# An encoder block: token tiles kept one by one, norms queued a group ahead, w_out read directly

**Profile.** The page is one execution under the profiler, slowest core; times in us unless marked ns, Lnnn a source line. Parts: engine busy times, 40 slices in busy tenths (PEclk is TensorE's granted clock), DMA queues, the critical chain, the costliest instruction groups (busy, mean ns, idle before and its releaser), DMA issues.

```text
span 3071.3 us, 39620 instructions; the slowest of 8 cores (3063.2 to 3071.3 us)
## 1 busy us (share of the span) xinstructions
PE 2907.2 (95%) x15184; PEld 1439.9 (47%) x15184; DVE 825.7 (27%) x1498; ACT 656.6 (21%) x1276; POOL 139.7 (5%) x251
## 2 busy tenths in 40 slices
PE   4668899999999999999999999999999999999997
PEld 3334556565655444444444444444444444444443
DVE  1353544444446554000000000000000011221212
ACT  2633235353435433000000000000010000000000
POOL 0001000000000000000000000000000000000010
PEclk8889999999999999999999999999999999999999
DMA  9566486646265579656353353453531484959582
GB/s 187 175 120 120 100 147 116 130 91 132 60 119 170 180 229 202 124 102 107 72 92 77 74 98 76 75 102 67 86 79 48 162 274 160 326 173 315 176 257 107
DMA packets 82346, 422.97 MB, mean 138 GB/s; under 512 B 10000, under 2 KB 18320, under 8 KB 40976
## 3 DMA queue, kind: packets, MB, share of 16 engines
q0 software_dynamic: 35792, 244.86, 39.6%
q1 hardware_dynamic: 46368, 175.58, 17.1%
HBM read 499.57 MB, written 96.47 MB: 194 GB/s over the span
## 4 chain that ended last, share of the span: by engine, by line
PE 82%; DVE 7%; DMA 3%; issue 3%; ACT 2%; another core or an unknown queue 2%; DVEq 0%; SPq 0%; ACTq 0%; POOL 0%; POOLq 0%
PE ps L1289 40%; PE ps L1395 19%; PE ps L629 11%; PE ps L1121 3%; PE ps L742 3%; PE ps L350 2%; PE ps L1406 1%; DMA arena<-x 1%; DMA arena<-cs 1%; DVE arena L1175 1%; DVE arena L661 1%; PE ps L866 1%; DMA arena<-wsc 1%; PE ps L801 1%
## 5 line engine op out<-in xcount | busy, mean ns | idle before, releaser
L1289 PE MATMUL ps<-arena 128*128 128x512 bf16 x5632 | 1218.8, 379 | 0.9 <-ACT arena L382 0.9
L1289 PEld LDWEIGHTS ps<-arena 128*128 128x128 bf16 x5632 | 549.6, 98 | 663.0 <-issue 2.9
L1395 PE MATMUL ps<-arena 128*128 128x512 bf16 x2640 | 570.0, 379 | 0.0
L629 PE MATMUL ps<-arena 128*128 128x512 bf16 x2048 | 477.8, 389 | 20.6 <-ACT arena L477 16.6
L1295 DVE TENSOR_TENSOR arena<-ps,arena 128x512 bf16<-128x512 f32 x176 | 121.7, 691 | 1111.2 <-PE ps L1289 1098.5
L1395 PEld LDWEIGHTS ps<-arena 128*128 128x128 bf16 x2640 | 258.3, 98 | 311.5
L1293 ACT ACTIVATE arena<-ps 128x512 f32<-128x512 f32 x176 | 105.1, 597 | 1074.7 <-PE ps L1289 1074.0
L629 PEld LDWEIGHTS ps<-arena 128*128 128x128 bf16 x2048 | 199.5, 100 | 252.4 <-issue 46.5
L1121 PE MATMUL ps<-arena 128*128 128x512 bf16 x1024 | 229.7, 381 | 0.8 <-DMA arena<-wsc 0.8
L1349 DVE TENSOR_TENSOR arena<-ps,arena 128x512 f32<-128x512 f32 x64 | 43.9, 686 | 416.6 <-PE ps L1395 401.8
L1353 ACT ACTIVATE arena<-arena 128x512 bf16<-128x512 f32 x64 | 40.3, 630 | 533.7 <-DVE arena L1351 531.5
(11 more groups left out here) (110 smaller groups left out, 1509.1 us busy)
## 6 DMA issues: line engine op xcount, KB each, us to landing
arena<-wsc POOLq DMA_DIRECT2D x83, 1024.0 KB, 6.8
arena<-w_ada POOLq DMA_DIRECT2D x48, 1024.0 KB, 11.9
arena<-x SPq DMA_DIRECT2D x32, 1024.0 KB, 10.2
arena<-w_gate POOLq DMA_DIRECT2D x22, 1024.0 KB, 11.2
arena<-w_up POOLq DMA_DIRECT2D x22, 1024.0 KB, 14.7
actd<-arena SPq DMA_DIRECT2D x88, 256.0 KB, 4.5
arena<-w_in POOLq DMA_DIRECT2D x20, 1024.0 KB, 16.4
wsc<-w_down POOLq DMA_DIRECT2D x20, 1024.0 KB, 21.3
```

What stands on the lines that cost most here:

```text
L629: ins = e.matmul(PS[bank][:, :], lhsT=slab[:, kc, fc * 128:(fc + 1) * 128], rhs=hT[:, kc, tt * 512:(tt + 1) * 512], start=(kc == 0), stop= ...
L1289: ins = e.matmul(PS[bank][:, :].rearrange("p (a b) -> p a b", b=128), lhsT=slab[:, kc, jj * 128:(jj + 1) * 128], rhs=h2T[tt][:, :, kc, :], ...
L1395: ins = e.matmul(PS[bo + m][:, :], lhsT=chv[:, a, m * 128:(m + 1) * 128], rhs=slab[:, a, :], start=(j == 0), stop=(j == NFC - 1))
```

**Timings so far.**

| | before |
|---|---|
| median of 3 runs | 3073.96 us |
| profiled execution, slowest core | 3072.88 us, span 3071.3 us |
| TensorE busy | 2907.2 us (95%) |
| VectorE, ScalarE busy | 825.7 us (27%), 656.6 us (21%) |
| TensorE busy from 115 to 154 us | 28.83 of 39.00 us |
| TensorE busy from 192 to 230 us | 20.33 of 38.00 us |
| TensorE's wait for w_out's bf16 copy (wsc) at the projection | 0.8 us, once |
| idle of the second norm's evictions on ScalarE (L1172), released by the h2 store | 37.6 us |

**Task.**

```python
mod = silu(c) @ w_ada + b_ada                      # 6 vectors of 2048: sh1, sc1, g1, sh2, sc2, g2
h = rmsnorm(x, norm1_g) * (1 + sc1) + sh1
proj = h @ w_in                                    # columns: pool 1024 | q | k | v | g, 1024 each
pooled = window means (2/4/8/16) minus token       # 4 groups of 256 channels, then pool_w, pool_scale
ret = bidirectional retention(q, k, v)             # 4 heads of 256, chunks of 128, rotary q and k
ret_out = silu(g) * head_rmsnorm(ret)
x = x + g1 * (concat(pool_out, ret_out) @ w_out)
h2 = rmsnorm(x, norm2_g) * (1 + sc2) + sh2
x = x + g2 * ((silu(h2 @ w_gate) * (h2 @ w_up)) @ w_down)     # 5632 wide
out = rmsnorm(x, final_g)
```

**Modification.**

`hT` becomes four blocks, one for each 512 tokens, instead of one block with the tokens innermost. The three w_out slabs that had been copied to a bf16 scratch in DRAM are loaded from w_out like the others. The norm job of tile m+1 is listed one group ahead of the transposes of tile m, and these now come before the pool group; the evictions of odd tiles are all on VectorE. Shift slabs use a ring of four buffers in place of two. The second norm's tiles of the third block (m 8 to 11) are placed directly and not read back.

```diff
-    NWS = 3
+    NWS = 0
...
-    def precast_out(i):
-        sc.dma("pool", d_pre[i], wsc[i], w_out[8 - NWS + i], writes=[B_wsc[i]])
...
-    hT = ar.at(o_hT, (KC, S), BF16)
+    hT = [ar.at(o_hT + t * 16384, (KC, 512), BF16) for t in range(4)]
...
-    B_ht = [[Buf(f"ht{t}_{kc}", o_hT + kc * 4096 + t * 1024, 1024) for kc in range(KC)] for t in range(4)]
+    B_ht = [[Buf(f"ht{t}_{kc}", o_hT + t * 16384 + kc * 1024, 1024) for kc in range(KC)] for t in range(4)]
...
-            if half == 0:
+            if half == 0 and m % 2 == 0:
                 sc.op("act", lambda e, o=o, i_=i_: e.activation(out=o, in_=i_, func=AF.Copy), writes=[PB[bank], B_hTa[m]])
             else:
-                sc.op("dve", lambda e, o=o, i_=i_: e.tensor_copy(out=o, in_=i_), writes=[PB[bank], B_hTb[m]])
+                sc.op("dve", lambda e, o=o, i_=i_: e.tensor_copy(out=o, in_=i_), writes=[PB[bank], B_hTb[m] if half else B_hTa[m]])
...
+    ring_sh = Ring([sW[2], sA[1], slot("kva", o_KV0), slot("kvb", o_KV0 + 8192)])
...
-            if 8 <= win_n[0] < 8 + NWS:
-                precast_out(win_n[0] - 8)
...
-            ada_loaded.append(ring_ada.load(w_ada[v * 8 + cb]))
-    mod_jobs = [mod_slab(ring_ada, v, cb, 3, ada_loaded, ada_load) for v, cb in ada_order]
+            ada_loaded.append((ring_sh if v == 0 else ring_ada).load(w_ada[v * 8 + cb]))
+
+    mod_jobs = [mod_slab(ring_ada, v, cb, 3, ada_loaded, None if j_ in (6, 7) else ada_load) for j_, (v, cb) in enumerate(ada_order)]
...
+    next(p1[4])
+    xload(8)
     for t in range(4):
         scale_tile(t)
         for q_, (gi, fc) in enumerate(units_a):
             m = (t + 1) * 4 + q_
-            if m < NCH:
-                next(p1[m])
-            pool_group(gi, fc, t)
+            if m + 1 < NCH:
+                next(p1[m + 1])
+                if m + 5 < NCH:
+                    xload(m + 5)
             if m < NCH:
                 next(p1[m], None)
-                if m + 4 < NCH:
-                    xload(m + 4)
+            pool_group(gi, fc, t)
             if t == 3 and q_ == 0:
-                win = pool_win(3, 0)
-                drain(win)
+                drain(pool_win(3, 0))
         if t == 2:
             small_loads()
+            for _ in range(4):
+                ada_load()
             prefetch_in(3)
-            ada_load()
-            ada_load()
...
-        if i < 8 - NWS:
-            sc.dma("pool", d_, flat, w_out[i], writes=[B_])
-        else:
-            sc.dma("pool", d_, flat, wsc[i - (8 - NWS)], reads=[B_wsc[i - (8 - NWS)]], writes=[B_])
+        sc.dma("pool", d_, flat, w_out[i], writes=[B_])
...
-                    d_ = not live[0] and m - 1 >= 12
+                    d_ = not live[0] and m - 1 >= 8
...
-        if m == 12:
-            reload_h2(2)
```

More of the change, by code:

```diff
@@ L253, in build_nc @@
     B_cat = [Buf(f"cat{i}") for i in range(8)]
-    d_pre = [sc.dsem(f"dprecast{i}") for i in range(NWS)]
     d_pred = sc.dsem("dprecastd")
-    def precast_out(i):
-        sc.dma("pool", d_pre[i], wsc[i], w_out[8 - NWS + i], writes=[B_wsc[i]])
     def precast_down(i):
@@ L435, in p1_gen @@
             sc.op("pe", fn, reads=[Bx, B_small], writes=[PB[bank]])
-            o = hT[:, half * 8:(half + 1) * 8, m * 128:(m + 1) * 128]
+            o = hT[m // 4][:, half * 8:(half + 1) * 8, (m % 4) * 128:(m % 4) * 128 + 128]
             i_ = PT[half].rearrange("p (a b) -> p a b", b=128)
-            if half == 0:
+            if half == 0 and m % 2 == 0:
                 sc.op("act", lambda e, o=o, i_=i_: e.activation(out=o, in_=i_, func=AF.Copy), writes=[PB[bank], B_hTa[m]])
             else:
-                sc.op("dve", lambda e, o=o, i_=i_: e.tensor_copy(out=o, in_=i_), writes=[PB[bank], B_hTb[m]])
+                sc.op("dve", lambda e, o=o, i_=i_: e.tensor_copy(out=o, in_=i_), writes=[PB[bank], B_hTb[m] if half else B_hTa[m]])
     def xload(m, reads=()):
@@ L473, in scale_tile @@
         for kc in range(KC):
-            t_ = hT[:, kc, t * 512:(t + 1) * 512]
+            t_ = hT[t][:, kc, :]
             rd = [B_ab1] + (B_hTa if kc < 8 else B_hTb)[t * 4:t * 4 + 4]
@@ L628, in fn @@
             for kc in range(KC):
-                ins = e.matmul(PS[bank][:, :], lhsT=slab[:, kc, fc * 128:(fc + 1) * 128], rhs=hT[:, kc, tt * 512:(tt + 1) * 512],
+                ins = e.matmul(PS[bank][:, :], lhsT=slab[:, kc, fc * 128:(fc + 1) * 128], rhs=hT[tt][:, kc, :],
                                start=(kc == 0), stop=(kc == KC - 1))
@@ L741, in fn @@
                     for kc in range(KC):
-                        ins = e.matmul(PS[bank][:, j * 256:(j + 1) * 256], lhsT=hT[:, kc, n * 128:(n + 1) * 128], rhs=slab[:, kc, :],
+                        ins = e.matmul(PS[bank][:, j * 256:(j + 1) * 256], lhsT=hT[n // 4][:, kc, (n % 4) * 128:(n % 4) * 128 + 128], rhs=slab[:, kc, :],
                                        start=(kc == 0), stop=(kc == KC - 1))
```

**Estimate beforehand.** The prediction took TensorE, 95% busy, to bound the kernel. With 9 to 11 us gained in the first token tiles and little elsewhere, it summed to 3074 - 11 = 3063 us, 3056 to 3071 in 8 of 10 cases.

**Outcome.** Run time went down by 0.54%.

The changed kernel took 3059.67 us (median of 5 runs) beside 3074.12 us for the kernel before on the same chip: 14.45 us less by these medians; the ratio on record is 0.9946 with a 95% interval of 0.9933 to 0.9958. The profiled execution took 3058.76 us, its slowest core spans 3057.2 us. Executions in which one half of the chip ran at a lower clock are left out of the ratios, and the times of the experiments are given without them.

The account below looks back on a forecast made before the run.

Parts of the forecast that it names:

- the rest is worth little: Outside the first four token tiles: little gain; no later shift slab wait, w_out wait 0.8 us, h2 tiles 1 us.
- the direct w_out loads: At the wait for the w_out copies: only 0.8 us stood there, counted among the parts worth little.
- 9 to 11 us from the first token tiles: First four token tiles, about 80 to 171 us: fourth tile starts at 160 to 162 instead of 170.58 us.
- The queued norms: First token tiles: norm queued one group ahead hides its chain behind that group, leaving about 22 us per tile.
- The three tile periods: First token tiles: about 22 us per tile, 66 for three, where the kernel before shows 89.9 us.
- the lower clock: First token tiles: 2 to 4 us for groups still starting at the lower clock, 5.31 instead of 3.62 us.
- The later start: First group: starts near 91.5 instead of 80.69 us, the fifth tile's square standing ahead of the first scaling on ScalarE.
- no gain from four shift slabs: After the first token tiles: no later wait for a shift slab in the trace, so little worth.
- the h2 tiles: Second norm's tiles placed directly: put at 1 us.

**Why the time came out as predicted, and the reasons did not.**

Forecast was 3063 us, within 3056 to 3071; measured 3059.67, where the kernel before takes 3074.12. The direction and the size were right, the place was wrong. That the number came out is luck: 9 to 11 us that were expected in the first token tiles came to 2 to 5, and 7.1 us came from a place that was put at 0.8.

**The main cause.** Half of the gain, and two thirds of what the median core gains, is a DMA transfer taken from a bad moment. The kernel before copies three w_out slabs to a bf16 scratch in DRAM, and issues the first copy at 393.7 us, just before the first head's rotary step. The rotary table needed next then came late, VectorE waited 8.94 us for it and TensorE 5.30 us for VectorE (8.1 to 9.8 and 4.5 to 6.2 us on the eight cores). Without the copy there, no core waits. Without the copies, that stretch is 7.1 us shorter on the median core, of 10.6 us that this core gains by the end. With the copies put back the changed kernel took 3066.05 and 3066.66 us; with the same copies moved behind that stretch the kernel before shows the 7.1 us step too, on the same bytes, though its times (3063.65 to 3076.27 us) alone would not show it. The Trainium skill, "DMA: Bandwidth & Descriptors", section "Issuing engines are not separate DMA queues", says that transfers started from different engines run on the same 16 DMA engines and interleave. This trace agrees: the copy is issued by GpSimd and the table by SyncE, packets of both queues moved from 405 to 415 us, and the table took 20.0 us to land, against 11.9 in the changed kernel.

**Failed: "the rest is worth little".** The prediction looked for the direct w_out loads at the projection alone, where the old wait was 0.8 us, and did not ask what the removed copies had run beside. VectorE's wait for the tables, and TensorE's for VectorE behind it, stood in the trace before.

**Failed: 9 to 11 us from the first token tiles.** The queued norms were expected to start the fourth tile's groups 9 to 11 us earlier, at 160 to 162 us. On the slowest core they start 0.7 us earlier, at 169.88 instead of 170.58, and by the first head the median core has gained 2.3 us (3.8 and 4.3 in two other kernels with the same order). Two terms were mis-sized. The three tile periods were put at 66 us, with 2 to 4 us for the lower clock; they took 75.5. Odd tiles are evicted by VectorE alone, behind the next x tile's multiplication by its norm, and TensorE waits for that at the odd tiles (1.03 us or a little more each, 5.7 us in five). A wait of 3.8 to 3.9 us for the scaling on ScalarE still stands at two tile starts, and one of 2.7 us for VectorE's part of it at the third; the first groups of the second and third tile took 5.36 and 4.96 us instead of 3.62. The later start was put at 91.5 us and was 94.36, behind a fifth x tile whose data came at 86.6. Giving back the old norm order took 3061.64 us, 2.0 us more than the changed kernel; letting one pool group run ahead of that norm took 3055.99 us, 3.7 us less. Some 2 us of such differences can be the execution: that x tile landed at 86.3 us on the changed kernel's median core and at 83.8 to 84.5 in all other traces.

**Held: no gain from four shift slabs.** From 77 us on TensorE waited for no w_ada slab, and so for none of the shift, before or after; the order of loads instead brings a 3.0 us wait for a w_in slab at 190 us, which the wait behind the decay tables absorbs (it falls from 16.6 to 11.9 us). This part was not run alone.

**Held, and undersized: the h2 tiles.** They were put at 1 us. With the reload put back the kernel took 3061.2 to 3063.2 us, about 2 us more. The prediction summed one core's trace, but the time is the slowest core's: four profiled kernels with the reload spread their cores over 5.6 to 10.3 us, four without it over 3.8 to 5.3. Other executions of these kernels spread somewhat more, up to 6.5 us without the reload and from 5.4 with it. In the profiled executions, the slowest core stands 5.3 us above the median before and 1.8 after. So of the 14.1 us by which the spans shrink (3071.3 to 3057.2), 3.6 are spread. That the reload makes this spread is likely, but shown by one pair of kernels alone, whose ratios overlap (0.9957 and 0.9946).

**Not seen: the parts need each other.** Direct loading without the new layout is no gain: in the kernel before it won 7.1 us at the tables and lost 11.0 at the projection, most of it in a 9.9 us wait for w_out, and ended at a ratio of 1.0013. The layout lets the last slabs start at 892 to 900 instead of 918 us.

**What to carry to other kernels.**

When a transfer is removed, look at what else was in flight while it ran, not only at who waits for it: a large copy that nobody waits for can hold up a small load that everybody waits for. A job queued ahead of time helps only if its data is there; put behind it nothing that could already run, on any of the in-order engines that it passes through. Where the time is that of the slowest core, read the spread of the cores as well as one trace.

**What the runs showed of the hardware that was not expected.**

A load of 512 KB took 20.0 us to land beside a 1 MB copy between DRAM buffers and three weight slabs, and 11.9 us in the changed kernel beside the same slabs without the copy (19.1 to 21.1 and 9.4 to 12.1 us over the cores of six traces). It landed about when the last of the large transfers issued ahead of it did: table and copy at 422.7 and 423.7 us before, table and w_in slab at 412.0 and 411.8 after; on all cores of all eight traces the two lie between 1.5 us one way and 3.2 us the other. The share of the DMA engines read 1.32 in that stretch, so packets overlap in that measure and it can pass 1. Waits of 4.5 to 6.2 us on TensorE, 5.3 on the core shown, went with a loss of 7.1 us on the median core: the granted clock read 0.85 and 0.80 in the 10 us stretches around the wait, and the next group took 4.64 us instead of 3.62. The moved copies gave times from 3063.65 to 3076.27 us, a far wider range than the changed kernel's 3058.76 to 3060.20; in the longest of them four cores read a granted clock of 0.971 to 0.978 and the others 0.979 to 0.981, and what spreads the rest was not found.
